# Input in five transfers, squares summed in four strips, constants loaded later, in an eight-core decoder layer

## The edit

- x comes in five transfers, of 1, 1, 2, 2 and 2 blocks; only the used 576 columns of the gate unit (288 KB) go between the first and the second. The constants (`wide`, 372 KB) come after the third unit of weights in one transfer, and the two small biases through GpSimd's queue.
- ScalarE runs one small Copy before x. ScalarE squares the even blocks, VectorE the odd ones, each into a buffer of its own.
- TensorE sums the squares in two batches, with 32 columns of ones into four strips of 32 partitions; the sums are copied out, and a product with 1/32 adds the strips and turns them to columns; the root is taken there.
- The sums of cached forget gates move to later units (scans from after the split of unit 1 to 3 to after that of unit 4, the store from unit 5 to unit 8).

```diff
+X_PARTS = (slice(0, 1), slice(1, 2), slice(2, 4), slice(4, 6), slice(6, 8))
+X_PART_OF = (0, 1, 2, 2, 3, 3, 4, 4)
...
-            for i in range(4):
-                sp.dma_start(xT[:, 2 * i:2 * i + 2, :], A["x"][:, 2 * i:2 * i + 2, :]).then_inc(S[f"x_in{i}"], 16)
+            for i, k in enumerate(X_PARTS):
+                sp.dma_start(xT[:, k, :], A["x"][:, k, :]).then_inc(S[f"x_in{i}"], 16)
                 if i == 0:
-                    sp.dma_start(raw[U_GATE], A["w_mix"][U_GATE]).then_inc(S[f"w_in{U_GATE}"], 16)
-                    sp.dma_start(wide_t[:, 0:2 * P], A["wide"][:, 0:2 * P]).then_inc(S["wide_in"], 16)
-            sp.dma_start(wide_t[:, 2 * P:], A["wide"][:, 2 * P:]).then_inc(S["wide_more"], 16)
-            sp.dma_start(gbias[:, :], A["gbias"]).then_inc(S["small_in"], 16)
-            sp.dma_start(mst[:, :], A["m"]).then_inc(S["small_in"], 16)
+                    sp.dma_start(raw[U_GATE][:, 0:KT * GR], A["w_mix"][U_GATE][:, 0:KT * GR]).then_inc(S[f"w_in{U_GATE}"], 16)
...
+                if u == U_QF + 1:
+                    sp.dma_start(wide_t[:, :], A["wide"]).then_inc(S["wide_more"], 16)
...
+            pool.dma_start(gbias[:, :], A["gbias"]).then_inc(S["small_in"], 16)
+            pool.dma_start(mst[:, :], A["m"]).then_inc(S["small_in"], 16)
...
+            act.wait_ge(S["lf_at"], 1)
+            a.activation(yss[0:PAGES, 0:1], quarter_of[0:PAGES, :], ACT.Copy, scale=1.0)
             act.wait_ge(S["gains_in"], 16)
             for kt in range(KT):
-                act.wait_ge(S[f"x_in{kt // 2}"], 16)
+                act.wait_ge(S[f"x_in{X_PART_OF[kt]}"], 16)
                 a.activation(h_hi[:, kt, :], xT[:, kt, :], ACT.Copy, scale=gains[:, kt:kt + 1]).then_inc(S["nhi_ready"], 1)
-                if kt >= 2:
-                    act.wait_ge(S["sq_used"], kt - 1)
-                a.activation(sq[kt % 2], xT[:, kt, :], ACT.Square).then_inc(S["sq_ready"], 1)
                 if kt == 0:
                     high(U_GATE)
-            for u in range(U_GATE + 1, SPLIT):
+                if kt % 2 == 0:
+                    a.activation(sq[kt], xT[:, kt, :], ACT.Square).then_inc(S["sq_act"], 1)
+            high(U_GATE + 1)
+            act.wait_ge(S["sq_used"], 1)
+            a.copy(halves(rb), two(4)).then_inc(S["root_done"], 1)
+            for u in range(U_GATE + 2, SPLIT):
                 high(u)
...
                 if u == SPLIT + 1:
                     act.wait_ge(S["zeroed"], 7)
-                    act.wait_ge(S["sq_used"], KT)
-                    a.activation(halves(rb), two(4), ACT.Sqrt, bias=epsc[:, 0:1], scale=1.0 / D)\
-                        .then_inc(S["root_done"], 1)
-                if u == U_QM:
+                    act.wait_ge(S["r_turned"], 1)
+                    a.activation(r_root[:, 0:4], PS[:, 3, 0:4], ACT.Sqrt, bias=epsc[:, 0:1], scale=1.0 / D)
+                    a.activation(r_root[0:TILE_ROWS[4], 4:5], PS[0:TILE_ROWS[4], 3, 4:5], ACT.Sqrt,
+                                 bias=epsc[0:TILE_ROWS[4], 0:1], scale=1.0 / D).then_inc(S["r_rooted"], 1)
+                if u == U_QM + 2:
+                    act.wait_ge(S["lf_sum"], 1)
+                    a.copy(lf_pair[:, 0:2 * PAGE], lf_s).then_inc(S["lf_hi"], 1)
+                if u == U_QM + 3:
                     act.wait_ge(S["lf_lo"], 1)
                     act.dma_start(lf_rows.rearrange("(r q) (g k) -> (q g) r k", q=4, g=PAGES),
...
+                if kt % 2:
+                    v.tensor_tensor(sq[kt], xT[:, kt, :], xT[:, kt, :], ALU.mult).then_inc(S["sq_dve"], 1)
...
-            lf_scans()
             for u in range(U_GATE + 1, SPLIT):
                 low(u)
...
                 low(u)
                 if u == SPLIT:
+                    dve.wait_ge(S["ones_ready"], 1)
+                    lf_scans()
...
+            def squares(n):
+                pe.wait_ge(S["ones_ready"], 1)
+                pe.wait_ge(S["sq_act"], 2 * (n + 1))
+                pe.wait_ge(S["sq_dve"], 2 * (n + 1))
+                for g in range(2):
+                    for j in range(4):
+                        last = mm(PS[j * QR:(j + 1) * QR, 4 + g, 0:HALF], ones_32[:, :],
+                                  sq[4 * n + j][:, g * HALF:(g + 1) * HALF], start=(n == 0), stop=(n == 1))
+                if n == 1:
+                    last.then_inc(S["sq_used"], 1)
...
-                if kt == 0:
-                    pe.wait_ge(S["wide_in"], 16)
-                pe.wait_ge(S["sq_ready"], kt + 1)
-                for g in range(2):
-                    last = mm(PS[:, 4 + g, 0:HALF], ones, sq[kt % 2][:, g * HALF:(g + 1) * HALF], start=(kt == 0),
-                              stop=(kt == KT - 1))
-                last.then_inc(S["sq_used"], 1)
+                if kt == KT // 2:
+                    squares(0)
+            squares(1)
```

More of the change, by code:

```diff
@@ L203, in build @@
         sel16 = sb("sel16", [P, P], F32R)
+        r_root = sb("r_root", [P, NTILE])
         q_fox = sb("q_fox", [P, NJ, P])
@@ L275, in build @@
         t1, t2, t3 = (take(NT)[0:HF] for _ in range(3))
-        sq = [take(NT) for _ in range(2)]
-        g_inv = sq[0][0:GR]
+        g_inv = take(NT)[0:GR]
+        at[0] = vals_at + NT
+        sq = [take(NT) for _ in range(KT)]
+        ones_32, part_32 = take(QR), take(1)
         assert at[0] <= end
@@ L336, in build @@
         lf_rows = nc.dram_tensor("lf_rows", (2 * HF, PAST), F32).ap()
[L338 to L341, removed]
+        names = """wide_more rows_in gains_in small_in idx_in own_in lg_in out_dma y_out zeroed idx_ready
+            c0_in sq_act sq_dve sq_used root_done r_rooted r_turned r_ready nhi_ready h_ready wh_ready wl_ready unit_done
+            q_tok q_turned q_act q_dve k_out gate_step gate_act rows_ready rows_act dve
+            lf_at lf_scan lf_mm lf_sum lf_hi lf_lo lf_out sel_ready ones_ready gate_raw rb_mm rb_ready dec_ready sc_evac k_used cols_evac
             mx_ready p_ready sx_t sx_act sx_dve o_new o_turned
@@ L348, in build @@
             silu gu_act hid_t hid_hi hid_lo x_end y_sq y_sum y_root y_ready""".split()
-        names += [f"x_in{i}" for i in range(4)] + [f"lf_in{i}" for i in range(4)] + [f"w_in{i}" for i in range(RAW + RAW_MORE)]
+        names += [f"x_in{i}" for i in range(len(X_PARTS))] + [f"lf_in{i}" for i in range(4)] + [f"w_in{i}" for i in range(RAW + RAW_MORE)]
         names += [f"k_in{i}" for i in range(CACHE_SLOTS)] + [f"v_in{i}" for i in range(VALUE_SLOTS)]
@@ L501, in high @@
                     act.wait_ge(S["unit_done"], u - SPLIT + 1)
-                a.copy(w_hi[u % SPLIT], raw[RAW_SLOT[u]]).then_inc(S["wh_ready"], 1)
+                n = KT * GR if u == U_GATE else UNIT
+                a.copy(w_hi[u % SPLIT][:, 0:n], raw[RAW_SLOT[u]][:, 0:n]).then_inc(S["wh_ready"], 1)
+            act.wait_ge(S["lf_at"], 1)
+            a.activation(yss[0:PAGES, 0:1], quarter_of[0:PAGES, :], ACT.Copy, scale=1.0)
             act.wait_ge(S["gains_in"], 16)
             for kt in range(KT):
-                act.wait_ge(S[f"x_in{kt // 2}"], 16)
+                act.wait_ge(S[f"x_in{X_PART_OF[kt]}"], 16)
                 a.activation(h_hi[:, kt, :], xT[:, kt, :], ACT.Copy, scale=gains[:, kt:kt + 1]).then_inc(S["nhi_ready"], 1)
-                if kt >= 2:
-                    act.wait_ge(S["sq_used"], kt - 1)
-                a.activation(sq[kt % 2], xT[:, kt, :], ACT.Square).then_inc(S["sq_ready"], 1)
                 if kt == 0:
                     high(U_GATE)
-            for u in range(U_GATE + 1, SPLIT):
+                if kt % 2 == 0:
[4 more added lines that the diff above has]
+            for u in range(U_GATE + 2, SPLIT):
                 high(u)
@@ L580, in _ @@
                     a.copy(halves(gx), two(6, slice(0, GR))).then_inc(S["gate_raw"], 1)
+                if u == SPLIT + 1:
+                    act.wait_ge(S["zeroed"], 7)
+                    act.wait_ge(S["r_turned"], 1)
[3 more added lines that the diff above has]
+                if u == U_QM + 2:
                     act.wait_ge(S["lf_sum"], 1)
                     a.copy(lf_pair[:, 0:2 * PAGE], lf_s).then_inc(S["lf_hi"], 1)
-                if u == SPLIT + 1:
-                    act.wait_ge(S["zeroed"], 7)
-                    act.wait_ge(S["sq_used"], KT)
-                    a.activation(halves(rb), two(4), ACT.Sqrt, bias=epsc[:, 0:1], scale=1.0 / D)\
-                        .then_inc(S["root_done"], 1)
-                if u == U_QM:
+                if u == U_QM + 3:
                     act.wait_ge(S["lf_lo"], 1)
@@ L591, in _ @@
                                   lf_pair.bitcast(F32).rearrange("p (r k) -> p r k", r=4)).then_inc(S["lf_out"], 16)
-                if u == U_OM + 1:
+                if u == U_OM + 2:
                     own_out(0, r_q[:, 0:1])
@@ L738, in low @@
                 dve.wait_ge(S["wh_ready"], u + 1)
-                v.tensor_tensor(w_lo[u % SPLIT], raw[RAW_SLOT[u]], w_hi[u % SPLIT].bitcast(F32), ALU.subtract)\
-                    .then_inc(S["wl_ready"], 1)
```

(49 more changed lines are left out.)

## The program it belongs to

```python
def _rmsnorm(x, g):
    y = x32 * lax.rsqrt(jnp.mean(x32 * x32, axis=-1, keepdims=True) + EPS)
    return (y * g).astype(x.dtype)
...
proj = jnp.matmul(_rmsnorm(x, g), w_in)      # q, k, v, o, gates of both head groups
...
lf_past = logf_pool[page_table].reshape(B, P, H_F)
c_past = lf_past - lax.cumsum(lf_past, axis=1, reverse=True)   # bias of the cached keys
```

## Where the time went without the edit

| what | value |
|---|---|
| median of 3 runs | 358.66 us (356.96 to 360.65) |
| the profiled execution | 357.94 us |
| its span on the slowest core (core 3) | 356.1 us |
| span of the fastest core (core 0) | 346.9 us |
| TensorE busy | 322.1 us (90%) |
| VectorE, ScalarE, GpSimd busy | 207.2, 170.9, 80.3 us |
| DMA over the span | 76.17 MB, mean 214 GB/s |
| chain that ended last, largest shares | PE 58%, DMA 22%, DVE 8%, ACT 6% |

### Profiler output for the unedited kernel

The page is one execution under the profiler, slowest core; times in us unless marked ns, Lnnn a source line. Parts: engine busy times, 40 slices in busy tenths (PEclk is TensorE's granted clock), DMA queues, the critical chain, the costliest instruction groups (busy, mean ns, idle before and its releaser), DMA issues.

```text
span 356.1 us, 4902 instructions; the slowest of 8 cores (346.9 to 356.1 us)
## 1 busy us (share of the span) xinstructions
PE 322.1 (90%) x1893; PEld 218.3 (61%) x1893; DVE 207.2 (58%) x348; ACT 170.9 (48%) x248; POOL 80.3 (23%) x86
## 2 busy tenths in 40 slices
PE   0599899999979999999999989996999999999881
PEld 0586578878867777765667654763655555555450
DVE  0447946499805202282524135567798878887873
ACT  1677656625403241242201043256877767776753
POOL 3200844556650000004535355200000000000000
PEclk9999999999998999999999998998999999999997
DMA  6976999666693200046444354899999999999911
GB/s 131 308 273 194 301 298 343 235 203 177 192 330 135 61 0 0 2 143 205 120 125 118 96 151 87 212 324 301 340 346 341 326 306 333 351 339 329 370 76 33
DMA packets 22739, 76.17 MB, mean 214 GB/s; under 512 B 3385, under 2 KB 4185, under 8 KB 22708
## 3 DMA queue, kind: packets, MB, share of 16 engines
q1 hardware_dynamic: 16620, 58.03, 50.3%
q0 software_dynamic: 5568, 17.56, 16.5%
q10 hardware_dynamic: 528, 0.26, 0.2%
HBM read 74.66 MB, written 1.18 MB: 213 GB/s over the span
## 4 chain that ended last, share of the span: by engine, by line
PE 58%; DMA 22%; DVE 8%; ACT 6%; issue 2%; another core or an unknown queue 1%; SPq 1%; DVEq 0%; ACTq 0%
DMA arena<-in_w_ff 19%; PE PS L1177 15%; PE PS L1178 13%; PE PS L1179 13%; DVE w_lo L739 6%; ACT w_hi L502 3%; PE PS L1270 2%; PE PS L1367 2%; DMA arena<-in_x 2%; PE PS L1200 2%; PE PS L1439 1%; DMA arena<-in_V,row_of 1%; PE PS L1428 1%; PE PS L1354 1%
## 5 line engine op out<-in xcount | busy, mean ns | idle before, releaser
L739 DVE TENSOR_TENSOR w_lo<-arena,w_hi 128x1024 fp32r<-128x1024 f32 x103 | 124.0, 1222 | 43.2 <-ACT w_hi L502 36.1
L502 ACT CAST w_hi<-arena 128x1024 fp32r<-128x1024 f32 x103 | 106.1, 1048 | 39.3 <-DMA arena<-in_w_ff 15.2
L1177 PE MATMUL PS<-h_hi,w_hi 128*128 128x260 f32 (+1 forms) x144 | 44.4, 308 | 12.9 <-DVE w_lo L739 12.7
L477 POOL DMA_INDIRECT arena<-in_V,row_of x32 | 31.3, 977 | 90.5 <-PE PS L1367 85.2
L462 POOL DMA_INDIRECT arena<-in_K,row_of x32 | 39.7, 1240 | 41.6 <-PE PS L1270 18.2
L1177 PE MATMUL PS<-w_hi,xn_hi 128*72 128x512 f32 x104 | 42.8, 411 | 4.0 <-DVE xn_lo L1141 2.1
L1177 PE MATMUL PS<-w_hi,h_hi 128*128 128x512 f32 (+2 forms) x104 | 44.3, 426 | 1.7 <-DVE w_lo L739 1.7
L1178 PE MATMUL PS<-h_lo,w_hi 128*128 128x260 f32 (+1 forms) x144 | 42.1, 292 | 2.0 <-issue 2.0
L1179 PE MATMUL PS<-h_hi,w_lo 128*128 128x260 f32 (+1 forms) x144 | 41.9, 291 | 0.0
L1178 PE MATMUL PS<-w_lo,xn_hi 128*72 128x512 f32 x104 | 41.5, 399 | 0.0
L1179 PE MATMUL PS<-w_hi,xn_lo 128*72 128x512 f32 x104 | 41.4, 399 | 0.0
(11 more groups left out here) (288 smaller groups left out, 396.2 us busy)
## 6 DMA issues: line engine op xcount, KB each, us to landing
arena<-in_w_ff SPq DMA_DIRECT2D x66, 512.0 KB, 18.6
arena<-in_w_mix SPq DMA_DIRECT2D x37, 512.0 KB, 9.8
arena<-in_x SPq DMA_DIRECT2D x4, 520.0 KB, 10.4
arena<-in_K,row_of POOLq DMA_INDIRECT x32
arena<-in_V,row_of POOLq DMA_INDIRECT x32
arena<-in_x_own SPq DMA_DIRECT2D x1, 288.0 KB
arena<-in_gain_row SPq DMA_DIRECT2D x1, 288.0 KB
o_y<-arena SPq DMA_DIRECT2D x2, 144.0 KB
```

The costliest lines, as they stand in the source:

```text
L477: p.indirect_dma_start(v_ring[g % VALUE_SLOTS], None, A["V"], bass.IndirectOffsetOnAxis(ap=row_of[:, PAGES - 1 - g:PAGES - g], axis=0))\
L502: a.copy(w_hi[u % SPLIT], raw[RAW_SLOT[u]]).then_inc(S["wh_ready"], 1)
L739: v.tensor_tensor(w_lo[u % SPLIT], raw[RAW_SLOT[u]], w_hi[u % SPLIT].bitcast(F32), ALU.subtract)\
L1177: mm(out, st_hi, mv_hi, start=first, stop=False)
```

## Forecast, written ahead of the run

Early own units were taken as bound by the DMA queue: 5.4 and 1.4 us of idleness plus 0.7 us for fewer bytes, 7.5 us, less 1.5 us for new waits, gives 6 us won: 352.5 us, range 347.5 to 358 us.

## On the chip

Change in run time: +1.6%.

The change made the kernel slower: 364.76 and 363.76 us, against a median of 360.65 us (356.96 to 363.49) before; the ratio is 1.0159, with a 95% interval of 1.0097 to 1.0220; the plain quotient of the middle times given here, 1.010, lies at its lower end.

A forecast was written before the change was run, and what follows sets the result against it.

The forecast's parts named there:

- the deduction of 1.5 us: Taken off the 7.5 us of winnable queue time for new waits, above all VectorE waiting for cached forget gates before its scans.
- the sum: Idle queue time of 5.4 and 1.4 us plus 0.7 us for fewer gate-unit bytes, 7.5 us, less 1.5 us, makes 6 us.
- the way in which the time could end on the other side: Forget-gate sums reach DRAM too late for the readback; first cached scores stall some 10 us, about 363 us; slower by over 1%: 0.08.
- The gate stage: First stage, up to the last sum of squares at 28.1 us: forecast to end at 17 to 18 us, 10 us sooner.
- The idle queues: Transfer queues standing still at the start: 5.4 us from 22.5 to 31.5 us and 1.4 us around 7.5 to 10.5 us.
- the hole around 27 us: DMA queues from 22.5 to 31.5 us: about 5.4 us idle because the six buffers were full, counted as winnable.
- The 1.4 us expected from the start: DMA queues around 7.5 to 10.5 us: 1.4 us more of idleness, counted as winnable.
- That time saved at the start travels to the end nearly whole: TensorE nearly always busy to 205 us, then feed-forward weights wait on buffers TensorE frees, so early savings should reach the end.

## Afterwards

### Why the prediction was wrong

The prediction was 352.5 us, 6 us faster, with 347.5 to 358 us as its range. Measured were 364.76 and 363.76 us, 1.6% slower.

**The main cause.** The change issues the store of the forget-gate sums behind the gathers of cached keys instead of ahead of them, and moves it nearer to the point where ScalarE waits for it. Beside the gathers the store takes 13.7 to 14.5 us to land instead of 6.0 to 7.0, ScalarE waits 10.4 to 11.2 us for it before it copies the first group of own products out of TensorE's accumulators (on core 6 it stood 0.80 us there before), and TensorE stands still for 8.45 us on core 6. With the gathers put behind the store and all else of the change left in place, the store lands in 7.2 to 7.7 us and the time is back at that of before (357.54 us against 357.81; ratio 0.9989, 0.9942 to 1.0036). ScalarE still waits some 4 us there, because the change leaves 3.4 us between the issue of the store and the wait, where it was 5.6 us. So of the 10 us by which the wait on core 6 grew, some 2 come from the nearer wait and some 8 from the longer landing (14.0 us against 6.0). With the gathers put ahead of the store in the kernel before, and nothing else changed, the store takes 16.9 to 18.4 us and the kernel slows by 2.89% (368.91 us, 1.56 to 4.23%). And with only ScalarE's wait moved away, the store still slow, the time is again no worse than before (357.05 us; ratio 0.9958, 0.9908 to 1.0008).

**The step that failed** is the deduction of 1.5 us "for new waits, above all VectorE waiting for the cached forget gates ahead of its scans". VectorE did not wait for them: with the change the first scan, at 27.22 us, starts as soon as the split before it ends. The new wait was ScalarE's on the store, for which the sum had no term, and it was 10.72 us on core 6. The prediction did name this chain as the way in which the time could end on the other side, about 363 us by a store that comes back too late, which is close to what was measured. That closeness is in part luck: the prediction held it for unlikely (0.08 for slower) and gave it another form: the readback of 12.7 us, with TensorE stalling at the first cached scores. The readback itself landed faster than before, in 2.9 us. What was missed is that the release of the key gathers is tied to a unit that now comes earlier, while the store was tied to a later one, so that two transfers changed their order without a line of the diff that touches the gathers; and that the store moved by three units while its wait moved by one.

**The gate stage.** For the sums of squares in the first stage an end 10 us sooner was forecast, at 17 to 18 us; it came about 6 us sooner, at 22.16 us. The half-size first transfer came early (ScalarE starts on x at 5.55 us), but ScalarE then waited 2.96 us for the second block of x, to 10.65 us, with the gate weights in front of it in the queue, and 3.71 us at the end for the sums of squares. On core 6 own unit 9 starts at 38.15 us against 42.16 us before, a lead of 4.0 us, which the wait more than takes back: the products for the keys of all rows then start at 55.44 us there against 49.42 us.

**The idle queues.** The sum was built on the time in which the transfer queues stood still, and expected 5.4 us from the hole around 27 us. With the change 2.85 us of that hole stayed (busy tenths of the DMA engines 9, 5, 1, 9, 9, 8 in slices of 1.5 us from 22.5 to 31.5 us), and the new one from 48 to 55.5 us (1, 0, 1, 2, 6) adds 6.0 us. The 1.4 us expected from the start did not come either: over the first 10.5 us the tenths leave 4.5 us idle, 4.35 before.

**That time saved at the start travels to the end nearly whole** held for the loss and not for the gain. In the kernel before with the gathers ahead of the store, 10.1 us lost at the start of the products for the keys became 11.1 us at the end (368.91 against 357.81 us). With the change and the gathers behind the store, with the change and ScalarE's wait moved, and with the change and the forget-gate sums at their old place (store issued 0.4 us ahead of the gathers, landing in 5.5 to 6.6 us), 3.7, 6.0 and 4.2 us won there (against a trace of the kernel before from another chip) became 0.3, 0.8 and 2.6 us in the time; in these kernels the median core gained 2.5 to 4.6 us and the slowest, which is the metric, 0.3 to 2.5 us. Why the slowest core follows less stays open. The gain that the rest of the change holds is thus between nothing and about 0.7%, by these runs; the 0.7% is from two executions only.

### What to carry to other kernels

When a change moves work earlier or later, list for each transfer what releases it, and see which transfers swap places: an order in the queues that nobody wrote down can be what a stage lives on. A small transfer that others wait for (here 256 KB in 512-byte pieces) should be issued ahead of bulk gathers on the same engines, or its waiters should be moved to where the data is really needed. And whoever moves a transfer should count how much work is left between it and its wait. An engine that feeds all others should not wait for a store at all if the buffer that it writes next is not the one being stored.

### What the runs showed of the hardware that was not expected

- How long a transfer of 528 small packets takes depends on whether the gathers are already moving: issued 0.4 us ahead of the gathers it lands in 6.0 to 7.0 us (5.5 to 6.6 us with the change and the forget-gate sums at their old place), 5 us behind the first of them in 13.7 to 14.5 us (16.9 to 18.4 us in the kernel before with the gathers released early). In the slow case, on core 6, its packets move one for one with those of the two other queues (192, 195 and 198 in 4 us). In the fast case most of it moves while only weights move beside it, and far faster than they: 379 packets to 50 of the weights and 5 of the keys in one us, 340 to 62 and none with the gathers put behind the store. Why its share drops so far once the keys move too stays open.
- After standing still for 8.45 us TensorE was granted 0.61 of its clock on average from 50 to 57 us, a mix of its two levels (1.2 and 2.4 GHz); products of 512 columns that follow each other by 0.23 us at the full clock followed each other by 0.43 us.
- The readback of 64 KB pieces lands in 2.9 us on core 6 after the change, where the transfer queues had run empty, and in 12.7 us on core 3 before it, where weights stood in front of it.
